# VectorE's order around the attention accumulators: a second copy for the compressed units, and three kinds of dense job after the unit

## What was changed

VectorE copies columns 64 to 96 of a compressed unit's accumulator (the sum of exponentials and the importance) into a new tile `shares`, and does the maximum, the reciprocal and the product from it. TensorE's wait before it writes that accumulator again goes by the copy in place of the product. In VectorE's loop the jobs `z`, `a` and `c` that have ended come after the step's accumulator in place of ahead of it.

```diff
--- before.py
+++ after.py
@@ -284,6 +284,7 @@
     top8 = ar("top8", [128, 4, 8], F32)
     negws = [ar("negw%d" % i, [128, 4, 32], BF16) for i in range(2)]
     rsc = ar("rsc", [128, 8], F32)
+    shares = ar("shares", [128, 4, 33], F32)
     at_M1_end = place["at"]
 
     at_M2 = place["at"]
@@ -369,6 +370,7 @@
     s_pb, s_pbe, s_cm, s_hid, s_c2, s_kcv = [sem(n) for n in ("pebias_mm", "pebias", "cmp_mm", "cmp_hid", "cmp2_mm", "KCVC")]
     s_S, s_exp, s_pv, s_O = [sem(n) for n in ("scores", "exp", "pv", "O_unit")]
     s_oc, s_r1, s_r2, s_ci, s_im = [sem(n) for n in ("O_cmp", "csum", "crecip", "cimp", "impacc")]
+    s_sh = sem("shares")
     s_impm, s_top, s_sel = [sem(n) for n in ("impm", "top8", "negw")]
     s_cf1, s_cf2, s_cf3 = sem("osum"), sem("orecip"), sem("ocoef")
     s_pr, s_o1, s_o2, s_ob = [sem(n) for n in ("prod", "o_add1", "o_add2", "obt")]
@@ -571,7 +573,7 @@
         if s.before:
             kind, i = s.before
             if kind == "c":
-                tensor.wait_ge(s_ci, i + 1)
+                tensor.wait_ge(s_sh, i + 1)
             else:
                 tensor.wait_ge(s_O, i + 1)
         if s.kind == "c":
@@ -910,14 +912,20 @@
         vector.wait_ge(s_pv, s.n + 1)
         if s.G >= 3:
             vector.wait_ge(s_pr, 4 * (s.G - 2))
+        sh = shares
+
         vector.tensor_copy(O_sts[s.G % 3][:, 0, :, s.hl, :], acc[:, :, 0:65]).then_inc(s_oc, 1)
-        vector.tensor_scalar(rsc[:, 0:4], acc[:, :, 64], 1e-30, None, op0=ALU.max).then_inc(s_r1, 1)
+        if c:
+            vector.wait_ge(s_ci, c)
+        vector.tensor_copy(sh[:, :, :], acc[:, :, 64:97]).then_inc(s_sh, 1)
+        vector.wait_ge(s_sh, c + 1)
+        vector.tensor_scalar(rsc[:, 0:4], sh[:, :, 0], 1e-30, None, op0=ALU.max).then_inc(s_r1, 1)
         vector.wait_ge(s_r1, c + 1)
         vector.reciprocal(rsc[:, 4:8], rsc[:, 0:4]).then_inc(s_r2, 1)
         vector.wait_ge(s_r2, c + 1)
         share = rsc[:, 4:8].unsqueeze(2).to_broadcast([128, 4, 32])
         dst = impacc if s.hl == 0 else impt
-        vector.tensor_tensor(dst[:, :, :], acc[:, :, 65:97], share, op=ALU.mult).then_inc(s_ci, 1)
+        vector.tensor_tensor(dst[:, :, :], sh[:, :, 1:33], share, op=ALU.mult).then_inc(s_ci, 1)
         if s.hl:
             vector.wait_ge(s_ci, c + 1)
             if s.hl > 1:
@@ -965,14 +973,21 @@
         vector.wait_ge(s_cw, 4)
         pos = 0
         for n in range(2, N_STEPS + 2):
+
+            held = []
             while pos < len(DENSE) and DENSE[pos].n <= n - 1:
-                dve_job(DENSE[pos])
+                if DENSE[pos].kind in "zac":
+                    held.append(DENSE[pos])
+                else:
+                    dve_job(DENSE[pos])
                 pos += 1
             s = STEPS[n - 2]
             if s.kind == "c":
                 dve_cmp(s)
             elif s.last:
                 dve_unit(s)
+            for j in held:
+                dve_job(j)
             for j, k in TAPS.get(n, ()):
                 dve_tap(j, k)
         for j in DENSE[pos:]:
```

## What the kernel has to compute

```python
def rmsnorm(x, w): ...                        # over the last axis
h = rmsnorm(x, norm_w)                        # x: 8 x 2048 x 1024
h_a, b_a, c_a, z_a, q, k_c, v_c, k_s, v_s, k_w, v_w, g_nsa, z_b, g_mix = split(h @ w_in)
u = c_a * h_a                                 # short conv: 3 taps over time
y_a = (b_a * (conv_b + conv_w[0]*u[t-2] + conv_w[1]*u[t-1] + conv_w[2]*u[t]) * silu(z_a)) @ w_proj_a
# NSA: 16 heads of 64, 4 groups of 4 heads; causal, ALiBi distance penalties
kc, vc = compress(k_c), compress(v_c)         # 127 compressed blocks
p_cmp = softmax(q kc^T);  o_cmp = p_cmp vc
imp = sum over the group's heads of p_cmp @ overlap        # 32 selection blocks
top 8 blocks by imp (three forced) -> o_slc = softmax attention over their keys
o_win = softmax attention over the last 512 keys
o = g0*o_cmp + g1*o_slc + g2*o_win            # g = sigmoid(g_nsa)
y_b = (o * silu(z_b)) @ w_proj_b
g = sigmoid(g_mix)
out = rmsnorm(x + (g[0]*y_a + g[1]*y_b) @ w_out, final_norm_w)
```

## Where the time went without the edit

| what | before |
|---|---|
| time, median of 3 runs | 1156.53 us (1156.47 to 1156.68) |
| profiled execution | 1155.73 us, span 1154.7 us, slowest of 8 cores (1151.8 to 1154.7) |
| TensorE / VectorE / ScalarE / GpSimd busy in the span | 95% / 48% / 59% / 25% |
| the same from 111 to 866 us (attention, 755 us) | 733.16 / 389.88 / 555.89 / 247.39 us |
| mean granted TensorE clock, attention | 1.00 of full speed |
| chain that ended last, by engine | PE 89%, issue 3%, DVE 3%, ACT 2%, DMA 2% |

### Its profile

How to read it: one execution, slowest core, us unless ns; L and a number is a source line. 1 busy time by engine, 2 the same in 40 slices (tenths; PEclk the granted TensorE clock), 3 DMA queues, 4 the chain that set the end, 5 groups by cost and what they waited for, 6 DMA issues and landing times.

```text
span 1154.7 us, 28214 instructions; the slowest of 8 cores (1151.8 to 1154.7 us)
## 1 busy us (share of the span) xinstructions
PE 1092.0 (95%) x9705; PEld 645.4 (56%) x9864; DVE 558.3 (48%) x1204; ACT 682.6 (59%) x1309; POOL 285.3 (25%) x335
## 2 busy tenths in 40 slices
PE   3898999999999999999999999999999999999997
PEld 1465666665666665666666565666564444444443
DVE  2745554544456454555554457555543232633236
ACT  3962677777766777767787776677772111321113
POOL 3200154150351513065325026360507000000000
PEclk9999999999999999999999999999999999999999
DMA  9961300003110200132020006302305942730006
GB/s 225 240 102 20 62 6 22 15 17 60 40 35 26 43 21 7 39 55 47 21 51 13 11 21 109 72 12 56 97 25 143 192 77 74 263 102 1 1 1 219
DMA packets 39350, 76.18 MB, mean 66 GB/s; under 512 B 4781, under 2 KB 24109, under 8 KB 38957
## 3 DMA queue, kind: packets, MB, share of 16 engines
q0 software_dynamic: 10224, 27.41, 14.7%
q1 hardware_dynamic: 28989, 46.95, 12.7%
HBM read 84.98 MB, written 16.78 MB: 88 GB/s over the span
## 4 chain that ended last, share of the span: by engine, by line
PE 89%; issue 3%; DVE 3%; ACT 2%; DMA 2%; SPq 1%; DVEq 0%; ACTq 0%
PE psb L663 19%; PE psb L478 19%; PE psb L560 14%; PE psb L586 9%; PE psb L431 8%; PE psb L452 5%; PE psb L636 5%; PE psb L440 2%; PE psb L563 2%; DMA s_xt<-x 2%; PE psb L550 1%; PE psb L580 1%; ACT s_Pb L768 1%; PE psb L565 1%; PE psb L533 1%
## 5 line engine op out<-in xcount | busy, mean ns | idle before, releaser
L768 ACT ACTIVATE s_Pb<-psb 128x512 bf16<-128x512 f32 (+1 forms) x864 | 462.5, 578 | 195.6 <-PE psb L563 106.9
L586 PEld LDWEIGHTS psb<-s_V,s_Pb 128*128 128x128 bf16 x3296 | 195.7, 98 | 130.2 <-issue 21.9
L478 PE MATMUL psb<-s_hT,s_wc 128*128 128x512 bf16 x983 | 255.1, 379 | 3.2
L586 PE MATMUL psb<-s_V,s_Pb 128*128 128x65 bf16 x3296 | 241.1, 193 | 11.4 <-ACT s_Pb L768 6.0
L560 PE MATMUL psb<-s_Q,s_KS 128*128 128x512 bf16 (+3 forms) x579 | 185.9, 344 | 0.0
L1067 POOL TENSOR_TENSOR s_prod<-s_O_st,s_coef 128x768 f32<-128x768 f32 x64 | 97.0, 1516 | 328.9 <-DVE s_coef L952 328.9
L478 PEld LDWEIGHTS psb<-s_hT,s_wc 128*128 128x128 bf16 x1024 | 95.2, 98 | 85.1 <-issue 1.8
L431 PE MATMUL psb<-s_hT,s_wa 128*128 128x512 bf16 x481 | 122.6, 386 | 9.4 <-DVE s_hT L879 7.4
L663 PE MATMUL psb<-s_hT,s_wt 128*128 128x512 bf16 x501 | 121.0, 382 | 2.8 <-DVE s_O_st L941 2.2
L560 PE MATMUL psb<-s_Q,s_KW 96*128 96x512 bf16 x448 | 118.4, 302 | 0.2 <-issue 0.2
L563 PE MATMUL psb<-s_tri,s_ident 128*128 128x128 bf16 x512 | 104.0, 220 | 2.2 <-DVE s_Q L839 1.9
(11 more groups left out here) (122 smaller groups left out, 1396.8 us busy)
## 6 DMA issues: line engine op xcount, KB each, us to landing
s_xt<-x SPq DMA_DIRECT2D x16, 512.0 KB, 19.3
s_wc<-w_conv POOLq DMA_DIRECT2D x32, 256.0 KB, 8.2
s_wt<-w_tail POOLq DMA_DIRECT2D x16, 512.0 KB, 19.3
s_xr<-x SPq DMA_DIRECT2D x16, 512.0 KB, 5.9
out<-s_os SPq DMA_DIRECT2D x16, 512.0 KB, 3.6
s_wa<-w_att POOLq DMA_DIRECT2D x14, 512.0 KB, 7.1
scr_a<-s_oas SPq DMA_DIRECT2D x32, 128.0 KB, 1.8
scr_b<-s_obs SPq DMA_DIRECT2D x16, 256.0 KB, 2.1
```

Of the source, the lines that this page charges most:

```text
L478: mm = tensor.matmul(bank[:, :], wc[s][:, k, :], hT[:, k, tcols(j.b)], start=(k == 0), stop=(k == 7))
L586: mm = tensor.matmul(acc[:, i * 65:(i + 1) * 65], P[:, at:at + 128], V2s[s.g % 2][:, p.kt, vb, :], start=(s.first and p.off == 0 and i == ...
L768: scalar.activation(P[:, 0:s.width], bank[:, 0:s.width], AF.Exp).then_inc(s_exp, 1)
```

## Forecast, written ahead of the run

TensorE bounds the attention stage (busy 733 of 755 us); 0.5 to 1 us from the product wait plus 2 to 2.7 from the copy waits gives 2.5 to 3.5 us off: 1153.8 us, range 1151.3 to 1157.0.

## On the chip

New time over old: 1.0081, so slower.

The changed kernel takes 1166.79 us where the kernel before takes 1156.53 us: 1.0081 times as long, 95% interval 1.0067 to 1.0095. The forecast was 1153.8 us.

What follows compares the result with a forecast made beforehand.

Steps and rivals of the forecast that it cites:

- The new order of the jobs: Attention stage: a unit's copy goes ahead of dense jobs waiting for ScalarE; 2 to 2.7 of 4.1 us of TensorE's waits saved.
- The rival that was named: Held jobs return bank and conv operands late; a dozen of 96 stall TensorE 0.5 us each: 1161 us; slower given 0.09.
- The one wait of 2.0 us gets that back: TensorE's wait behind the product of importance and share: accumulator released some 0.5 us earlier, gaining 0.5 to 1 us.
- Fits in the 365 us that it idles: Attention stage: added copies cost VectorE about 64 x 0.35 = 22 us, which its idle time there takes in.
- old prices: VectorE's work on a compressed unit's accumulator: maximum 151 ns and product 292 ns, as in the kernel before.

## Looking back

### Why the prediction was wrong

The forecast was 2.5 to 3.5 us off the time; the kernel became some 10 us slower (1166.79 against 1156.53 us; 1.0081 times, 1.0067 to 1.0095). The main cause: the change makes VectorE's work on a compressed unit longer, by a second copy, and above all because operations that read SBUF stood still until an operation that GpSimd was in the middle of had ended. These are the maximum and the product, which the change moved to SBUF, and the sum behind them, which the longer work pushed into GpSimd's. At the worst place, near 320 us, the stretch from a compressed unit's first copy to the next job grew from 1.49 to 3.26 us, and TensorE's wait for the attention unit behind it from 0.96 to 2.74 us. Behind such waits TensorE's granted clock fell to half on most cores. With GpSimd's operations shortened in both kernels the change cost about 2.4 us in place of some 10 us.

- **The new order of the jobs was right in kind; in size it was lucky.** It was given 2 to 2.7 us for letting a unit's copy go ahead of a job that ScalarE reads first. Alone it gave a ratio of 0.9982 (0.9971 to 0.9993), some 2.1 us. It took away the first of two waits at two places (about 0.9 us each), and left the second (1.0 us), in front of which VectorE does two K casts of 0.7 us each that are not held. But near 700 us it added 0.7 us of such waits, so that only 0.9 us are gained in all. The rest is seen in the clock, which the forecast did not count: behind the same wait of 2.2 us at the start of the tail it fell to half on all 8 cores before and on 1 of 8 with the order alone, which is worth some 1.7 us (one profiled execution of each). The rival that was named, stalls over PSUM banks that the held jobs return late, did not come: TensorE's waits for accumulators fell from 4.1 + 2.0 to 2.9 + 2.3 us with the order alone, no wait of a dense job came up, and the kernel was faster.
- **"The one wait of 2.0 us gets that back" failed.** It was taken that a release 0.5 us earlier after the unit's first copy is one that TensorE sees. The wait, near 112 us, grew to 2.3 us. Four compressed units follow one another there with K and V casts between. From the second of them on VectorE works with hardly a gap and is behind, and each unit's longer chain puts the next one's copy later.
- **"Fits in the 365 us that it idles" failed.** This step put the added copies at nothing for TensorE. The cost of the added copy was sized about right (0.35 us forecast; 0.28 us and a gap of 0.11 us measured). But the idle time is a sum over 755 us. In front of the places where TensorE waits for VectorE, VectorE has next to none, and what is added to its chain is added to the wait. Near 320 us on core 0: with the new order alone, chain 1.49 us and wait 0.96 us; the change with GpSimd's operations short, 2.10 and 1.58 us; the change, 3.26 and 2.74 us. Chain and wait grow by the same 0.6 and 1.2 us: the first step is the copy with its gaps, the second the time behind GpSimd.
- **The sources of the operations were left out of the sum.** The maximum and the product kept their old prices though they moved from PSUM to SBUF. Their medians hardly moved (0.15 to 0.17 us, and 0.29 us); their longest were 0.69 and 0.67 us. Putting both reads back to PSUM with the copy kept, and the release again after the product, gave 1.0042 (1.0025 to 1.0059), about half the loss: what is left is the copy's length, the later release (a wait of 1.8 us near 704 us), and the sum of two SBUF tiles, which the longer chain pushed into a GpSimd operation (0.59 in place of 0.29 us).
- **The clock was left out.** The sum counted a wait at its own length. On core 0, the slowest, the clock cost 14.0 us after against 5.8 us before, up to 8.2 of the 13.2 us by which its span grew; on core 5, whose mean clock was no lower than before, the span grew by 5.5 us. The page "TensorE: Matmul & The Clock Gate" of the Trainium skill (section "What's actually happening") says that the throttled state is the default and that activity releases it. The rows agree: the falls stand behind TensorE's waits, and a wait of 2.74 us near 320 us was followed by 5.9 us at 0.50, a further 2.95 us lost.

How the 10 us split between length, GpSimd and clock is shown in steps only, and the two halves of the change do not add up: the copy alone cost 1.0048 (1.0031 to 1.0066) in the old order and 1.0099 (1.0081 / 0.9982) on top of the new one. Part of that difference is seen. Near 320 and 510 us the new order takes away the first of two waits, but with the copy the second is longer (near 320 us 2.7 us in place of 0.9 and 2.2 us), and the clock fell on 6 and 8 cores where the copy alone had 4 and 6. Near 705 us the copy alone has a wait of 0.6 us and the order alone one of 0.7, but the full change has 0.8 and 1.6 us. The 0.8 us comes behind a conv tap that took 1.06 us beside GpSimd's operations, and is gone with these short (0.55 us); the 1.6 us stays as long with them short, so it is not theirs. A kernel with the early release and no read from SBUF was not tried, so its share stays open.

### What to carry to other kernels

An engine with half its time idle can still be what the bottleneck waits for at a few places; look up those places, and price an addition there at full length. Before moving an operand from PSUM to SBUF to free an accumulator, see what GpSimd does at that moment: here the move cost more than the release gave. Make two changes, such as an order and a copy, in two steps, and do not count on adding them up: here the order alone was worth 2 us, the copy alone cost between 5 and 6, and both together cost some 10.

### What the runs showed of the hardware that was not expected

A maximum over 4 elements a partition took 0.68 us in place of 0.17 us, since it began 0.82 us into a GpSimd multiplication of 1.47 us; reading PSUM it never took over 0.164 us, and from SBUF with GpSimd's operations short never over 0.173 us. The reciprocal, whose input and output are also in SBUF, stayed at 177 to 180 ns in all kernels. And the same wait did not lower the clock of all cores: one of 2.7 us near 320 us did so on 6 of 8, one of 1.6 us there on 1, and one of 2.2 us at the start of the tail on 8 of 8 before and on 1 of 8 with the new order alone.
